# One-core encoder layer: order of the last loads and products, and who scales which of the last tiles

### What is the reference?

```python
# moe(x): 16 routed experts, top 2 of one group, D_EXPERT = 256, and a shared one
h = silu(xt @ w_gate[e]) * (xt @ w_up[e]) * gates[e]
y = sum_e h @ w_down[e]
shared = (silu(xt @ ws_gate) * (xt @ ws_up)) @ ws_down
x = layer_norm(DEEPNORM_ALPHA * x + (y + shared), ln2_g, ln2_b)
# layer_norm: (x - mean) * rsqrt(var + 1e-5) * g + b
```

### What was edited?

- SyncE loads the first late activations ahead of the last routed expert's gate and up, the norm's vectors ahead of the other two late activations, and asks for `gx_made` only ahead of tile 8 of the sums' rows.
- TensorE makes the last routed down product after the first quarter of the late step's product and not after the second, its first half by parts of the split weights.
- The offset is added by one product a bank in place of two: the operand `b_two` has the high part in partitions 0 to 63 and the low part in 64 to 127, and `both` has two half identities for each. Two of the three offsets are made ahead of the last down product.
- TensorE scales tiles 8, 9 and 10 and no longer tile 7. The order of tiles is 0 to 11, and the work of ScalarE and VectorE on them is placed anew.

```diff
--- before.py
+++ after.py
@@ -366,17 +366,18 @@
         zbst = tri[:, 64:76].rearrange("p (a b) -> p a b", b=6)
         zmv = tri[:, 80:80 + 2 * TILES].rearrange("p (t a) -> p t a", a=2)
 
-        Z_ORDER = (0, 1, 2, 3, 4, 6, 7, 5, 8, 9, 10, 11)
+        Z_ORDER = tuple(range(TILES))
         Z_BN, Z_ACT = Z_ORDER[0:1], Z_ORDER[1:]
 
 
-        Z_PE = (7, 8, 9, 10)
+        Z_PE = (8, 9, 10)
         Z_DVE = tuple(t for t in Z_ORDER if t not in Z_PE)
         zpart = tri[:, 104:104 + 2 * TILES].rearrange("p (t c) -> p t c", c=2)
 
 
-        b_hi, b_lo = (gu1[1][:, D * c:D * c + D] for c in range(2))
-        ident_r = gu1[1][:, 2 * D:2 * D + P]
+
+        b_two = gu1[1][:, 0:D]
+        both = gu1[1][:, 2 * D:2 * D + P]
         zdiag = tail_t[:, 0:len(Z_PE) * P].rearrange("p (t c) -> p t c", c=P)
 
         def acc_loaded(t):
@@ -859,37 +860,41 @@
                     sp.wait_ge(S["wg_lo"], j * KD + (KD // 2 + KD // 2 * half))
                     load_raw_gu(w_gate[e], w_up[e], half)
 
-            with sp.Fori(0, more * 2 + 3) as j:
+            def load_late(n):
+                for part in range(2):
+                    sp.dma_start(plain(xg_of(LATE0 + n)[part][:]), t_d[n, part]).then_inc(S[f"late_ld{n}"], 16)
+
+            with sp.Fori(0, more * 2 + 2) as j:
                 load_gu(j + 1)
                 load_d(j)
 
+
+            sp.wait_ge(S["gx_made"], EARLY + 2)
+            load_late(0)
+            load_gu(more * 2 + 3)
+            load_d(more * 2 + 2)
 
             for half in range(2):
                 wait("wg_lo", (more * 2 + 4) * KD + (KD // 2 + KD // 2 * half))
                 load_raw_gu(ws_gate, ws_up, half)
 
-            def load_late(n):
-                for part in range(2):
-                    sp.dma_start(plain(xg_of(LATE0 + n)[part][:]), t_d[n, part]).then_inc(S[f"late_ld{n}"], 16)
-
-            sp.wait_ge(S["gx_made"], EARLY + 2)
-            load_late(0)
             load_d(more * 2 + 3)
+            wait("wg_lo", (more * 2 + 6) * KD)
+            sp.dma_start(ln2g, ln2_g.partition_broadcast(P)).then_inc(S["ln2_loaded"], 16)
+            sp.dma_start(ln2b, ln2_b.partition_broadcast(P)).then_inc(S["ln2_loaded"], 16)
             wait("gx_made", more * 2 + (EARLY + 4))
             load_late(1)
             load_late(2)
             wait("wd_lo", more * 8 + 20)
             load_raw_d(ws_down)
 
-            wait("wg_lo", (more * 2 + 6) * KD)
-            sp.dma_start(ln2g, ln2_g.partition_broadcast(P)).then_inc(S["ln2_loaded"], 16)
-            sp.dma_start(ln2b, ln2_b.partition_broadcast(P)).then_inc(S["ln2_loaded"], 16)
-
             for half in range(2):
                 wait("y_st0" if half == 0 else "y_st1", more * 32 + 64)
             acc_t = acc_d.rearrange("(t p) d -> t p d", p=P)
-            wait("gx_made", more * 2 + (EARLY + 5))
             for t in Z_ORDER:
+                if t == 2 * EARLY + 2:
+
+                    wait("gx_made", more * 2 + (EARLY + 5))
                 sp.dma_start(base[:, t, :], acc_t[t]).then_inc(S[f"rows_ld{t}"], 16)
             for n, t in enumerate(Z_DVE[:-1]):
                 sp.wait_ge(S["fin_ready"], n + 1)
@@ -1253,11 +1258,11 @@
                     if after is not None:
                         after(f)
 
-            def ddn(q, s, half, n):
+            def ddn(q, s, half, n, by_parts=False):
 
                 if half == 0:
                     pe.wait_ge(S["h_lo"], q + 1)
-                    if n == 0 or EARLY <= n <= LATE0:
+                    if (n == 0 or EARLY <= n <= LATE0) and not by_parts:
                         pe.wait_ge(S["wd_lo"], 4 if n == 0 else (q - (EARLY - 2)) * 4)
                 if n > 0:
                     pe.wait_ge(S["y_read0" if half == 0 else "y_read1"], q)
@@ -1266,6 +1271,8 @@
                 rows = half_rows(n, half)
                 for k in range(2):
                     for c in range(2):
+                        if by_parts:
+                            pe.wait_ge(S["wd_lo"], (q - (EARLY - 1)) * 4 + (2 * k + c + 1))
                         a, b = s * 512 + k * 256 + half * P, k * D + 512 * c
                         last = three(bank[4 + 2 * half + c][0:rows, :], h_hi[:, a:a + rows], h_lo[:, a:a + rows],
                                      wd_hi[:, b:b + 512], wd_lo[:, b:b + 512], k == 0, k == 1)
@@ -1296,9 +1303,9 @@
 
                 def first_late(f):
 
-                    if f == 1:
+                    if f == 0:
                         for half in range(2):
-                            ddn(q - 1, 1 - s, half, n - 1)
+                            ddn(q - 1, 1 - s, half, n - 1, half == 0)
 
                 among = {0: first, EARLY: first_routed, LATE0: first_late}.get(n)
                 dgu(q, s, n, among)
@@ -1379,9 +1386,6 @@
             for n in range(LATE):
                 d_step(more * 2 + (EARLY + 4 + n), (n + 1) % 2, LATE0 + n)
             end = more * 2 + (EARLY + 4 + LATE - 1)
-            for half in range(2):
-                ddn(end, LATE % 2, half, LATE0 + LATE - 1)
-
             def offsets(n):
 
                 if n == 0:
@@ -1389,9 +1393,14 @@
                 if n >= 2:
                     pe.wait_ge(S[f"y_read{n - 2}"], end + 1)
                 for c in range(2):
-                    for part in (b_hi, b_lo):
-                        nc.tensor.matmul(bank[2 * n + c][:], ident_r, part[:, 512 * c:512 * c + 512],
-                                         start=part is b_hi, stop=False)
+                    nc.tensor.matmul(bank[2 * n + c][:], both, b_two[:, 512 * c:512 * c + 512],
+                                     start=True, stop=False)
+
+            pe.wait_ge(S["hx_made"], end + 1)
+            offsets(0)
+            offsets(1)
+            for half in range(2):
+                ddn(end, LATE % 2, half, LATE0 + LATE - 1)
 
             def scaled_rows(n, t):
 
@@ -1401,11 +1410,8 @@
                     nc.tensor.matmul(bank[2 * n + c][:], zdiag[:, n, :], base[:, t, 512 * c:512 * c + 512],
                                             start=False, stop=True).then_inc(S["z_summed"], 1)
 
-            offsets(0)
-            offsets(1)
             scaled_rows(0, Z_PE[0])
             offsets(2)
-            offsets(3)
             for n in range(1, len(Z_PE)):
                 scaled_rows(n, Z_PE[n])
 
@@ -1781,8 +1787,11 @@
                     y_rows(q - 1, 0)
                 if n == LATE0 + 1:
                     act.wait_ge(S["ln2_loaded"], 32)
-                    copy(ident_r, ident)
-                    copy(b_hi, ln2b).then_inc(S["b_split"], 1)
+                    for h in range(2):
+                        own = slice(HD * h, HD * h + HD)
+                        copy(both[own, :].rearrange("p (a c) -> p a c", a=2),
+                             ident[own, own].unsqueeze(1).to_broadcast([HD, 2, HD]))
+                    copy(b_two, ln2b).then_inc(S["b_split"], 1)
                 if soon:
                     xg_high(q + 1, 0, n + 1)
                 if n == LATE0:
@@ -1801,13 +1810,14 @@
                     act.wait_ge(S["wg_lo"], (q - (EARLY - 2)) * KD - KD)
                     act.sem_inc(S["steps_late"], 1)
                     z_stats(1)
+                    z_stats(2)
                 if last:
-                    for t in (3, 4, 6, 7):
+                    for t in (4, 5, 6, 7):
                         z_stats(t)
                 act.wait_ge(S["gate_made"], q + 1)
                 nc.scalar.activation(hidden(sg[:, s, :], n), hidden(bank[0][:], n), ACT.Silu).then_inc(S["sg_ready"], 1)
                 if n == LATE0 + 1:
-                    z_stats(2)
+                    z_stats(3)
                 if not soon and EARLY <= n < LATE0 - 1:
                     xg_high(q + 1, 0, n + 1)
                 act.wait_ge(S["hx_made"], q + 1)
@@ -1874,15 +1884,13 @@
                 act.wait_ge(S["fin_act"], n + 1)
                 act.dma_start(out_t[t], base[:, t, :]).then_inc(S["out_st0"], 16)
 
-            for t in (5, 8):
-                z_stats(t)
+            z_stats(8)
             scales(0, Z_PE[0])
             z_stats(9)
             scales(1, Z_PE[1])
             z_stats(10)
             scales(2, Z_PE[2])
             z_stats(11)
-            scales(3, Z_PE[3])
             for n, t in enumerate(Z_PE):
                 rows_out(n, t)
 
@@ -2226,22 +2234,23 @@
                 if EARLY < n + 1 <= LATE0:
                     gu_split(q + 1, 1 - s, n + 1)
                 if last:
-                    for t in (2, 3, 4):
-                        z_out(t)
+                    z_out(4)
+                    z_out(5)
                 if n == LATE0 + 1:
                     dve.wait_ge(S["b_split"], 1)
-                    V.tensor_tensor(b_lo, ln2b, plain(b_hi), ALU.subtract).then_inc(S["b_ready"], 1)
+                    V.tensor_tensor(b_two[HD:P, :], ln2b[HD:P, :], plain(b_two[HD:P, :]), ALU.subtract)\
+                     .then_inc(S["b_ready"], 1)
                 if soon:
                     xg_low(q + 1, 0, n + 1)
```

(14 more changed lines are left out.)

### What does the profiler show before the change?

The page is one execution under the profiler, slowest core; times in us unless marked ns, Lnnn a source line. Parts: engine busy times, 40 slices in busy tenths (PEclk is TensorE's granted clock), DMA queues, the critical chain, the costliest instruction groups (busy, mean ns, idle before and its releaser), DMA issues.

```text
span 1216.4 us, 22118 instructions
## 1 busy us (share of the span) xinstructions
PE 1200.7 (99%) x8040; PEld 1077.8 (89%) x8040; DVE 724.8 (60%) x1796; ACT 591.5 (49%) x1463; POOL 218.7 (18%) x276
## 2 busy tenths in 40 slices
PE   9999999999999999999899999999999999999998
PEld 9998888888888888888778888899989999999895
DVE  3222455655565556555767878668856556656358
ACT  4332344544454445444552434244556756766556
POOL 1121001200120012001211122000224423432223
PEclk9999999999999999999989999999999999999999
DMA  9787674365436643667745333493899999999994
GB/s 274 225 302 227 155 196 101 79 165 136 101 80 153 149 101 79 156 164 217 259 140 220 124 122 125 162 360 124 265 335 286 286 287 264 282 295 272 350 311 188
DMA packets 164676, 246.93 MB, mean 203 GB/s; under 512 B 41536, under 2 KB 111424, under 8 KB 163776
## 3 DMA queue, kind: packets, MB, share of 16 engines
q1 hardware_dynamic: 149408, 190.72, 51.5%
q0 software_dynamic: 11776, 41.95, 14.0%
q10 hardware_dynamic: 3408, 13.16, 2.7%
HBM read 150.59 MB, written 65.31 MB: 177 GB/s over the span
## 4 chain that ended last, share of the span: by engine, by line
PE 71%; issue 13%; DVE 5%; DMA 5%; POOL 3%; ACT 1%; POOLq 1%; ACTq 0%; SPq 0%; DVEq 0%
PE bank L916 15%; PE bank L918 15%; PE bank L917 15%; PE bank L1049 9%; PE bank L1036 5%; PE bank L1027 4%; PE bank L1028 3%; PE bank L910 3%; DMA raw_gu<-in_w_up 2%; DMA acc_scratch<-slab,dstc 1%; POOL c_work L2527 1%; DVE w_gu_lo L2180 1%; DVE c_work L2073 1%; DVE c_work L2071 1%; POOL Q L2554 1%
## 5 line engine op out<-in xcount | busy, mean ns | idle before, releaser
L1523 ACT ACTIVATE b_work<-b_work 128x256 f32<-128x256 f32 (+3 forms) x288 | 148.1, 514 | 232.6 <-DVE b_work L1976 232.5
L916 PE MATMUL bank<-xgT_hi,w_gu_hi 128*128 128x224 f32 (+1 forms) x704 | 195.8, 278 | 0.9 <-DVE xgT_lo L2031 0.5
L918 PE MATMUL bank<-xgT_hi,w_gu_lo 128*128 128x224 f32 (+1 forms) x704 | 194.8, 277 | 0.0
L917 PE MATMUL bank<-xgT_lo,w_gu_hi 128*128 128x224 f32 (+1 forms) x704 | 194.7, 277 | 0.0
L1985 DVE COPY b_work<-bank 128x256 f32<-128x256 f32 (+2 forms) x256 | 112.7, 440 | 117.3 <-PE bank L1036 116.3
L916 PEld LDWEIGHTS bank<-xgT_hi,w_gu_hi 128*128 128x128 f32 x704 | 135.0, 192 | 3.2 <-DVE xgT_lo L2031 1.4
L917 PEld LDWEIGHTS bank<-xgT_lo,w_gu_hi 128*128 128x128 f32 x704 | 135.0, 192 | 0.7
L918 PEld LDWEIGHTS bank<-xgT_hi,w_gu_lo 128*128 128x128 f32 x704 | 135.0, 192 | 0.0
L2554 POOL CAST Q<-Q 128x512 fp32r<-128x512 f32 x48 | 53.4, 1143 | 431.5 <-DVE w_k_lo L1915 225.8
L1036 PE MATMUL bank<-keep,b_work 128*128 128x128 f32 x608 | 114.7, 274 | 3.1 <-ACT b_work L1523 3.1
L1036 PEld LDWEIGHTS bank<-keep,b_work 128*128 128x128 f32 x608 | 79.4, 139 | 36.4 <-ACT b_work L1523 7.8
(11 more groups left out here) (247 smaller groups left out, 2831.6 us busy)
## 6 DMA issues: line engine op xcount, KB each, us to landing
raw_gu<-in_w_gate SPq DMA_DIRECT2D x32, 512.0 KB, 8.8
raw_gu<-in_w_up SPq DMA_DIRECT2D x32, 512.0 KB, 9.6
raw_d<-in_w_down SPq DMA_DIRECT2D x16, 1024.0 KB, 9.7
Q<-stage_hi SPq DMA_DIRECT2D x96, 128.0 KB, 2.4
Q<-stage_lo SPq DMA_DIRECT2D x96, 128.0 KB, 2.4
o_scratch<-b_work SPq DMA_DIRECT2D x36, 264.0 KB, 3.3
wo_scratch<-a_work POOLq DMA_DIRECT2D x16, 512.0 KB, 4.6
w_o<-wo_scratch SPq DMA_DIRECT2D x16, 512.0 KB, 5.8
```

Source lines behind the costliest of these rows:

```text
L916: nc.tensor.matmul(o, w_hi, x_hi, start=first, stop=False)
L917: nc.tensor.matmul(o, w_hi, x_lo, start=False, stop=False)
L918: return nc.tensor.matmul(o, w_lo, x_hi, start=False, stop=last)
L1523: nc.scalar.activation(prob[:, u % 2, 0:n], prob[:, u % 2, 0:n], ACT.Exp, scale=-1.0, bias=o[:, HD:HD + 1], accum_out=o[:, HD + 1:HD + 2])\
```

### How long did it take before?

| | before |
|---|---|
| median of three runs | 1217.03 us (1216.11 to 1217.27) |
| the profiled execution's own time | 1218.3 us |
| its span | 1216.4 us |
| PE, DVE, ACT, POOL busy | 99%, 60%, 49%, 18% of the span |
| granted TensorE clock, mean | 0.997 |
| hardware queue q1, software queue q0 | 51.5% and 14.0% of 16 engines' span |

### What happened to the run time?

Run time went up by 0.91%.

| | before | after |
|---|---|---|
| median of the timed runs | 1217.03 us (1216.11 to 1219.99, 5 runs) | 1228.43 us (1227.26 to 1230.05, 5 runs) |
| ratio to before, 95% interval | | 1.0091 [1.0079, 1.0103] |
| span of the profiled execution | 1216.4 us | 1227.8 us |
| its own time | 1218.3 us | 1229.7 us |
| granted TensorE clock, mean | 0.997 | 0.992 |

The change costs 11.4 us where 2 us of gain were forecast. From the page of the kernel after: the busy engines, and the granted clock in 40 slices; then the clock of the kernel before.

A forecast was written before the change was run, and what follows sets the result against it. The prediction took the last 100 us to bound: scatter-adds, then row loads, then VectorE and ScalarE nearly without a gap. VectorE's end about -1, ScalarE's last copies about 1.8 us sooner: 1217.0 - 2 = 1215; predicted 1214.9, between 1211 and 1219.5.

The forecast's parts named there:

- 2 MB of late activations ... go one step earlier, out of the stretch where the transfer engines are full: Loads of the last 100 us: 2 MB loaded from 1122.05 move earlier, expected to relieve the last two scatter-adds by 4.5 us.
- The two scatters give back 4.5 us.: Last two scatter-adds of routed expert products: some 4.5 of their 17.8 us saved, so row loads start near 1162.
- The earlier down product gains only where its scatter is not still waiting for the previous one.: Last routed down product, made earlier: a gain only if its scatter-add need not wait for the previous one; no size given.
- Removed from TensorE: most offset products and one scaled tile: TensorE after its last down product: all but two of sixteen offset products go, and one of four scaled tiles (three take 5.42 us).
- ScalarE's last copies 1.8 us sooner: Kernel's end: ScalarE's last copies, ending at 1212.4 behind TensorE, and the last store come sooner if tile 10's centring is in time.
- VectorE's end moves by -4.5 + 1.4 + 1.5 + 0.7: VectorE's end at 1211.5: scatters -4.5, tile 7's second pass 1.4, waiting for statistics 1.5, smaller things 0.7; about -1 us.
- The other side as forecast: Scatters stay at 11.55 us beside gain and offset loads, statistics hold TensorE 3.4 us: 1220 us; slower was given 0.16.

### Why was the prediction wrong?

The forecast was 1214.9 us, 2 us faster, between 1211 and 1219.5; the measured time is 1228.43 us, ratio 1.0091 [1.0079, 1.0103].

**The main cause.** SyncE's queue now has 2 MB of late activations ahead of the last routed expert's gate and up weights. Loaded alone in that place, with nothing else changed, they made the kernel slower by a ratio of 1.0071 [1.0053, 1.0090], 8.6 us; with them put back, the loss of the changed kernel fell from 11.4 to 5.5 us. In the trace of the changed kernel the last of these weights landed at 1123.46, ScalarE waited 8.07 us for them, and its and VectorE's later work, which includes the halves of the gathered activations that TensorE needs next, stood behind that wait in program order. TensorE waited 5.3 us and then ran at a granted clock of 0.50 (1.2 GHz) for the work up to about 1134 us. The gap and the slow stretch together are worth 8 us by the trace: eight transposes took 1.54 us in place of 0.66, and some ten 512-column products 0.43 us each in place of 0.23, together about 2.9 us, and 5.3 + 2.9 = 8.2.

This is the failed step of the forecast: "2 MB of late activations ... go one step earlier, out of the stretch where the transfer engines are full". It weighed what the load leaves and not what it stands in front of. The stretch that it enters was about as full as the one that it leaves (DMA share 1.00 to 1.07 from 1100 to 1116 us and 1.05 to 1.12 from 1120 to 1128 us, in the trace of the kernel before), and behind it there were weights that were needed soon. Two runs show that the cost is delay of these weights past a slack, and not a price of the bytes in this step: the same 2 MB in the same step, but behind the gate and up weights, left the changed kernel at 1221.4 us (1.0041), the time it has with the load put back (1.0048); and 1 MB in the bad place, the rest of the kernel as before, cost nothing, 1.0004 [0.9995, 1.0014], with 2.12 us of ScalarE's wait and none of TensorE's. The Trainium skill, on its page "DMA: Bandwidth & Descriptors", section "Queues, rings and completion order", says that each DMA engine consumes the descriptors of one issuing engine's queue in ring order; the trace agrees: the fourth gate and up transfer, behind the 2 MB, landed 17.39 us after its issue began, where in the kernel before no transfer into this buffer took over 10.0 us in the same stretch. The Trainium skill's page "TensorE: Matmul & The Clock Gate", section "Part 1: The HAM clock gate", has an idle TensorE fall to 1.2 GHz; the granted clock of 0.50 behind the 5.3 us gap agrees.

**"The two scatters give back 4.5 us."** This was the largest term of the forecast, expected from taking the 2 MB out of the late stretch. They gave back nothing: 12.56 + 6.58 us in the changed kernel against 11.55 + 6.24. With the 2 MB moved alone, the stretch from the next-to-last scatter-add to the load of the rows was 21.56 us, against 21.15 us before. The transfers issued last ahead of that scatter-add, some 7 us before it, are the 4 MB of the other late activations, and the change leaves these there; that they are what slows it is argued and not shown, as no run moved them. With the norm's vectors (gain and offset, 1 MB) ahead of them, the stretch is 22.1 to 22.4 us in three kernels, and 21.2 to 21.6 us in those without. So this term had the wrong sign, by some 0.6 to 0.9 us in the traces.

**"The earlier down product gains only where its scatter is not still waiting for the previous one."** The traces bear this out: ScalarE waits 7.98 us for the previous scatter-add in the changed kernel (7.39 us before), so the product's place gained nothing that they show. No run took that part away alone.

**"Removed from TensorE: most offset products and one scaled tile", and ScalarE's last copies 1.8 us sooner.** The products did go, but TensorE now waits 3.6 us for VectorE's centring of tile 8 before its scaled tiles. Counted from the start of the row load, ScalarE's last copies end at 48.4 us in the changed kernel and at 45.9 us in the kernel before, 2.5 us later. The forecast made this gain depend on the centring of tile 10 being in time, and then counted it as if it were; it was the centring of tile 8 that was late.

**"VectorE's end moves by -4.5 + 1.4 + 1.5 + 0.7".** The terms were the scatters, tile 7's second pass, VectorE's waits for statistics, and small things. Without the -4.5 that is +3.6, and the changed kernel with all loads in their old order has +3.5 us, 1.0029 [1.0018, 1.0041]. But the agreement is luck: it is of the sum and not of the mechanism. Counted from the row load, VectorE's own end came 2.65 us later there, and its waits ahead of the gating of the second late step were 2.7 us against 2.3, so 0.4 us more and not 1.5. Leaving out the second pass on tile 7 gave nothing (1.0044 [1.0030, 1.0057]). The forecast missed a second chain: with tile 7 gone from TensorE's tiles, ScalarE makes each scale directly behind the statistics of the same tile and waits for GpSimd's root each time, 1.9 + 1.4 + 0.9 us, where before one tile's statistics lay between. Moving the scales one tile later alone gave nothing either (1.0038 [1.0023, 1.0052]); with both, the ratio was 1.0015 [1.0006, 1.0024], and the stretch from ScalarE's first statistics to the end 45.4 us, against 47.5 with neither and 48.0 and 47.4 with one. The step in the times, 1.7 us, is within overlapping intervals, so the two chains rest on these single traces as much as on the times.

**The other side as forecast.** It was put at 1220 us, by scatter-adds that don't get faster and statistics that hold TensorE. Both happened (12.6 us; a wait of 1.6 us for the gate's activation, where 3.4 was forecast), and without the moved load the kernel takes 1221 to 1222 us. What took it to 1228 wasn't among the rivals, and the range of 1211 to 1219.5 had no room for either, nor for the 1220 us of this other side.

### What carries over to other kernels?

When a load is moved earlier, list what now stands behind it in its queue, and for each of those the time from landing to need; bytes that fit in this slack are free (1 MB here), and those past it come back on the compute engines, at a higher rate if TensorE's clock falls in the gap. Bytes that nothing needs yet go behind the last load that is needed soon, not ahead of it. When a tile is taken from a list that one engine works through in step with another, look at the pairing that the list's shift makes: a result asked for right after it was ordered is a wait each time, and leaving out work on one engine can show nothing while a second chain of the same length holds the end.

### What did the runs show of the hardware that was not expected?

- Issuing itself can take long when much has been issued just ahead. The third 512 KB transfer of the last routed gate and up held SyncE for 5.48 us with 4 MB issued in the 5 us before it (5.13 us in the kernel with the load moved alone), 3.25 us with 3 MB, and 0.98 us with 2 MB, in the kernel before. SyncE is then late for everything behind it too. The bytes alone don't set it: with the same 2 MB ahead, the same transfer took 0.37 to 2.27 us in other steps of the kernel before, and one fourth transfer there took 6.63 us.
- 2 MB more in the queue put off the landing of the transfer behind them by at least 8.9 us: to 1123.46, where in the kernel before ScalarE read it at 1114.6 without a wait. (With 1 MB more it was 1117.6.) 4.1 us of this were there already when its issue began. From 1090 to 1130 us the core moved 304 GB/s on average, and SyncE's queue had 61% of the engines' time; the gathers and scatter-adds had 38.7%. In the kernel before it was 293 GB/s, with 60% and 42.3%.
- A TensorE gap of 5.3 us cost another 2.9 us, by a clock of 0.50 for about 6 us behind it.
